# One transfer for both token tiles and the identity, small row transfers behind it, and fewer zero products

## The edit

The identity and the two epsilon columns move to the end of the constants; the constants and `X` become neighbours in one tile `KX`, so that identity, epsilons and both token tiles are contiguous in each partition, in device memory (`in_x`) as in SBUF. One transfer brings them, and one semaphore replaces three. GpSimd's two row transfers wait for that semaphore. The fills between and behind the turns go from 12 and 9 calls to 4 and 7; the 22 before them stay.

```diff
+HEAD = ("ident", "eps", "gn_eps")
...
-        X = sb("X", [P, 4, D])
+        KX = sb("KX", [P, NCONST + 4 * D])
+        KC = KX[:, 0:NCONST]
+        X = KX[:, NCONST:].rearrange("p (t d) -> p t d", d=D)
...
         def pe_start():
             pe.wait_ge(vector_done, at("fill zero"))
             pe_fill(22, ADR[:, 0:P])
-            pe.wait_ge(loaded["ident"], at("ident in"))
+            pe.wait_ge(loaded["x"], at("x in"))
             for t in range(2):
                 pe_turn_tile("mix0", t, XN1)
-                pe_fill((12, 9)[t], ADR[:, 0:P])
+                pe_fill((4, 7)[t], ADR[:, 0:P])
...
             for t in range(2):
-                act.wait_ge(loaded[f"x{t}"], at(f"x{t} in"))
-                act.wait_ge(loaded["ident"], at("ident in"))
+                act.wait_ge(loaded["x"], at("x in"))
                 act_rms("mix0", t, four(JK0[:, t, :]))
...
-            head = P + 3
+            tail = KPLAN[HEAD[0]][0]
...
-            first("x0", X[:, 0:1, :], T["x"][:, 0:1, :])
-            first("ident", KC[:, 0:head], T["const"][:, 0:head])
-            first("x1", X[:, 1:2, :], T["x"][:, 1:2, :])
+            first("x", KX[:, tail:NCONST + 2 * D], T["x"])
             first("colp", CP[:, :], T["colp"])
...
                 if i == 0:
-                    sp.wait_ge(loaded["x1"], at("x1 in"))
-                    first("const", KC[:, head:], T["const"][:, head:])
+                    sp.wait_ge(loaded["x"], at("x in"))
+                    first("const", KC[:, 0:tail], T["const"])
...
+            pool.wait_ge(loaded["x"], at("x in"))
             load("start", ALr, row("a_log"))
             load("start", DTr, row("dt"))
```

More of the change, by code:

```diff
@@ L65, in shape_constants @@
     late = ["carry"] + [f"pair{k}" for k in range(6)] + ["own_ident", "own_upto", "own_before", "spare"]
-    return {k: np.ascontiguousarray(c[k], dtype=np.float32) for k in [k for k in c if k not in late] + late}
+    order = [k for k in c if k not in HEAD and k not in late] + late + list(HEAD)
+    return {k: np.ascontiguousarray(c[k], dtype=np.float32) for k in order}
 def rope_constants():
@@ L184, in row_plan @@
     return out, at
-LOADS = ("x0", "x1", "ident", "colp", "const", "start", "mix_rows", "ctx", "ple0", "rel", "ple1", "even", "bias", "odd", "rows0", "rows1", "gates", "wide", "cols0", "cols1")
+LOADS = ("x", "colp", "const", "start", "mix_rows", "ctx", "ple0", "rel", "ple1", "even", "bias", "odd", "rows0", "rows1", "gates", "wide", "cols0", "cols1")
 CPLAN, NCOL = column_plan()
@@ L245, in build @@
         gate_rows = nc.dram_tensor("gate_rows", (2, 2, 2, KT, P), F32, kind="Internal").ap()
-        X = sb("X", [P, 4, D])
+        KX = sb("KX", [P, NCONST + 4 * D])
+        KC = KX[:, 0:NCONST]
+        X = KX[:, NCONST:].rearrange("p (t d) -> p t d", d=D)
         HT = sb("HT", [P, KT, 512])
         ring = sb("ring", [P, RING, SLOT])
-        KC = sb("KC", [P, NCONST])
         CP = sb("CP", [P, NCOL])
@@ L2500, in build @@
         F["left"] = [F["left"][:, j] for j in range(4)]
-        assert NCONST >= KPLAN["carry"][0] + 1024
+        assert KPLAN[HEAD[0]][0] >= KPLAN["carry"][0] + 1024
         def cup_pair(i, p):
@@ L3803, in tokens @@
         return np.ascontiguousarray(v[0].reshape(2, P, -1).transpose(1, 0, 2))
-    return {"W": W, "colp": colp, "rowp": np.ascontiguousarray(rowp), "const": np.concatenate(list(CONST.values()), 1),
+    return {"W": W, "colp": colp, "rowp": np.ascontiguousarray(rowp), "const": np.concatenate([v for k, v in CONST.items() if k not in HEAD], 1),
             "adaT": np.ascontiguousarray(f["w_ada_2"][0].T[0:36 * P].reshape(36, P, D).transpose(1, 0, 2).reshape(P, -1)),
             "crow": np.concatenate([f["c_2"][0].reshape(-1), f["c_ctx_2"].reshape(-1)])[None, :],
-            "x": tokens(f["x"]), "ctx": tokens(f["ctx_2"]),
+            "x": np.concatenate([CONST[k] for k in HEAD] + [tokens(f["x"]).reshape(P, -1)], 1), "ctx": tokens(f["ctx_2"]),
             "pT": np.ascontiguousarray(f["p"][:, 0].transpose(0, 2, 1).reshape(2, 2, P, SEQ).transpose(0, 2, 1, 3).reshape(2, P, 512)),
```

## The computation

```python
def rmsnorm(x, g, eps=NORM_EPS):
    xf = x.astype(jnp.float32)
    y = xf * lax.rsqrt(jnp.mean(xf * xf, -1, keepdims=True) + eps)
    return (y * g.astype(jnp.float32)).astype(x.dtype)

for i in range(DEPTH):
    h = rmsnorm(x, norm_mix_g[i])
    if i % 2 == 0:
        proj = h @ even_w_in[e]          # and the recurrent mixers on proj
        ...
    else:
        mix = chunk_band_attention(h, ...) @ attn_w_out[o]
    x = x + mix
    hf = rmsnorm(x, norm_ffn_g[i])
    x = x + jnp.square(jax.nn.relu(hf @ mlp_w1[i])) @ mlp_w2[i]
    x = x + rmsnorm(p[i] @ ple_w_proj[i], ple_norm_g[i]) * jax.nn.sigmoid(x @ ple_w_gate[i])
```

## Where the time went without the edit

| what | value |
|---|---|
| median of three runs | 1968.71 us |
| time of the profiled execution | 1969.65 us |
| its span in the profile | 1967.9 us |
| TensorE matmul busy | 1932.4 us (98%) |
| TensorE weight load busy | 1377.8 us (70%) |
| VectorE busy | 1229.5 us (62%) |
| ScalarE busy | 392.1 us (20%) |
| chain that ended last, by engine | TensorE 90%, VectorE 8%, ScalarE 1% |
| mean granted TensorE clock | 0.998 |

### Its profile

One profiled execution on the slowest core, in us unless ns is written; L12 is line 12 of the kernel. 1 busy time (PEld: TensorE's weight loads), 2 busy tenths in 40 slices (PEclk: granted clock), 3 DMA queues, 4 the chain that ended last, 5 costly groups with the idle time before them and its releaser, 6 DMA issues.

```text
span 1967.9 us, 26312 instructions
## 1 busy us (share of the span) xinstructions
PE 1932.4 (98%) x11442; PEld 1377.8 (70%) x11442; DVE 1229.5 (62%) x1736; ACT 392.1 (20%) x813; POOL 34.3 (2%) x65
## 2 busy tenths in 40 slices
PE   9999999999999999999999999999999999999998
PEld 8886669844675896448854558888874466669973
DVE  4545748775547697835435876455555667836776
ACT  3323020001215100042113732111110112421110
POOL 0000000000000000000000000000000000000000
PEclk9999999999999999999999999999999999999999
DMA  6444955654443655433151012222224452224442
GB/s 256 188 157 187 348 204 193 225 224 165 188 176 125 217 207 222 194 129 118 59 214 43 1 43 81 91 86 86 86 86 157 179 209 107 86 86 172 172 169 88
DMA packets 27364, 296.26 MB, mean 151 GB/s; under 512 B 3232, under 2 KB 3648, under 8 KB 10352
## 3 DMA queue, kind: packets, MB, share of 16 engines
q1 hardware_dynamic: 19728, 261.83, 35.2%
q0 software_dynamic: 7520, 32.74, 4.7%
HBM read 293.48 MB, written 1.08 MB: 150 GB/s over the span
## 4 chain that ended last, share of the span: by engine, by line
PE 90%; DVE 8%; ACT 1%; issue 1%; DVEq 0%; ACTq 0%
PE bank L347 88%; DVE small L884 1%; PE bank L710 1%; DVE arena L905 1%; PE bank L808 0%; DVE arena L506 0%; DVE arena L721 0%; DVE arena L664 0%; ACT arena L842 0%; DVE arena L879 0%; DVE arena L898 0%; DVE arena L1133 0%; DVE arena L620 0%; DVE arena L2709 0%; DVE HT L2579 0%
## 5 line engine op out<-in xcount | busy, mean ns | idle before, releaser
L347 PE MATMUL bank<-arena 64*64 64x64 f32 (+8 forms) x4592 | 645.4, 321 | 12.2 <-DVE arena L506 2.4
L347 PEld LDWEIGHTS bank<-arena 128*128 128x128 f32 (+3 forms) x4592 | 439.7, 168 | 197.8 <-issue 158.8
L347 PE MATMUL bank<-HT,ring 128*128 128x128 f32 (+1 forms) x2400 | 393.0, 323 | 2.5 <-DVE arena L2853 1.3
L347 PEld LDWEIGHTS bank<-HT,ring 128*128 128x128 f32 x2400 | 349.8, 191 | 41.4 <-issue 12.0
L347 PE MATMUL bank<-ring,arena 128*128 128x512 f32 (+1 forms) x594 | 261.4, 593 | 0.0
L347 PEld LDWEIGHTS bank<-ring,arena 128*128 128x128 f32 (+1 forms) x594 | 111.5, 190 | 135.5 <-issue 135.2
L347 PE MATMUL bank<-ring,HT 128*128 128x512 f32 (+1 forms) x480 | 189.4, 552 | 1.0 <-ACT HT L2062 0.8
L347 PE MATMUL bank<-arena,ring 128*128 128x128 f32 (+4 forms) x1158 | 187.2, 322 | 0.0
L347 PEld LDWEIGHTS bank<-arena,ring 128*128 128x128 f32 (+3 forms) x1158 | 165.4, 189 | 15.1 <-issue 2.0
L347 PEld LDWEIGHTS bank<-ring,HT 128*128 128x128 f32 x480 | 85.4, 190 | 97.8 <-issue 94.6
L719 ACT ACTIVATE arena<-bank 128x512 f32<-128x512 f32 (+2 forms) x101 | 54.5, 568 | 363.5 <-PE bank L347 363.2
(11 more groups left out here) (335 smaller groups left out, 1606.4 us busy)
## 6 DMA issues: line engine op xcount, KB each, us to landing
ring<-in_W SPq DMA_DIRECT2D x111, 2048.0 KB, 7.8
arena<-in_adaT POOLq DMA_DIRECT2D x36, 512.0 KB, 5.0
arena<-in_W SPq DMA_DIRECT2D x5, 2048.0 KB, 11.8
ring<-in_W SPq DMA_DIRECT2D x6, 1536.0 KB, 8.7
ring<-in_W SPq DMA_DIRECT2D x4, 1024.0 KB, 9.2
arena<-in_rel POOLq DMA_DIRECT2D x1, 2048.0 KB, 9.8
arena<-in_rpb POOLq DMA_DIRECT2D x1, 2048.0 KB, 9.8
arena<-gate_rows POOLq DMA_DIRECT2D x1, 2048.0 KB, 14.9
```

The source lines that it names most:

```text
L347: return nc.tensor.matmul(out_, lhsT, rhs, start=start, stop=stop, skip_group_check=True)
```

## Expected

The prediction took TensorE to bound the kernel, the opening included; twenty matmul records fewer at 0.112 us each gave 1968.7 - 2.2 = 1966.5 us, with a range of 1964.6 to 1968.5 us.

## Timing with the edit

Run time stayed within half a per cent, up by 0.21%.

The changed kernel takes 1972.57 us (median of 12 runs), the kernel before beside it 1968.15 us: a ratio of 1.0021, 95% interval 1.0013 to 1.0028. It is slower by 4.4 us. The profiled execution has a span of 1970.5 us (1972.27 us by its time), that of before 1967.9 us (1969.65 us).

What follows compares the result with a forecast made beforehand.

Steps and rivals of the forecast that it cites:

- The opening: Before the mixing stage: twenty fewer records in TensorE's queue save 2.2 us, with the single transfer landing at about 5.7 us.
- Late data, the feared way to a slower kernel: Opening: single transfer lands only at 10.5 us, the mixing stage starts 1.4 us later than before, 1970.1 us in all.
- As TensorE paces all behind it, the end moves as much: From the mixing stage to the end: the 2.2 us won at the start carry through whole, giving 1966.5 us.
- the sum: Whole kernel: 1968.7 us before, less 2.2 us for twenty records at 0.112 us each, gives 1966.5 us.

## Afterwards

### Why the prediction was wrong

**The main cause.** The changed kernel is slower by 0.21% (1972.57 against 1968.15 us) because cutting twenty matmul records from the start of TensorE's stream moved the later boundaries of its 16 KB instruction blocks by 40 instructions (20 matmuls and their weight loads) against the program. The move itself shows near 175 to 180 us, where idle time without any wait breaks a group of 48 products: behind 12 of them in all three traced kernels with the old number of records, behind 32 in all four with twenty fewer. Earlier in the program, one fetch now came behind a 2 MB weight transfer. TensorE stood still for 3.00 us at 117.88 us, and in the profiled execution ran the next products at half clock (granted clock 0.57 from 121 to 125 us, 8.85 us for a group that takes 7.17 us). The fewer products in the stream are enough: the kernel before with nothing but the fills cut took 1974.85 us, with a gap of 3.09 us at the same records. The changed kernel with all its fills back took 1968.17 us without a gap. With few but wide fills, which start the mixing stage about as late as before, it took 1973.35 us with a gap of 3.10 us. That the weight transfer is what the fetch waits for is shown by the changed kernel with that one transfer cut to a sixteenth: no gap, and 1967.97 us against 1969.74 us of the kernel before beside it.

On what the trace shows there, the Trainium skill's page "Runtime: NRT & Kernel Launch", section "Instruction fetch mechanics", states that the sequencer fetches 16 KB blocks of 256 instructions through a DMA queue of its own while it executes, and that crossing a boundary is "mostly hidden". The 16 KB packets of the instruction queue agree; "hidden" does not hold at this place, where the crossing cost 3.00 us. By an estimate with the Trainium skill's 256 instructions a block, the 90 packets of that queue hold 23,040, and the trace of the changed kernel has as many records of TensorE (11,422 matmuls and 11,618 weight loads).

**The opening: right.** The forecast took 2.2 us out of TensorE's queue and had the single transfer land at 5.7 us. It landed at 5.71 us, and the mixing stage began at 12.93 instead of 14.90 us, 1.97 us earlier. The small difference is the first weight block, forecast by about 12 us and there at 12.8 us; TensorE waited a moment for it. Both halves of the change are needed for this gain: with the old transfers and the cut fills the block lands near 14.8 us and the stage starts at 14.91 us; with the new transfers and the old fills it starts at 14.83 us.

**Late data, the feared way to a slower kernel: did not come.** The single transfer had everything in SBUF in good time. The kernel got slower 105 us later, in a stage that the change does not touch.

**"As TensorE paces all behind it, the end moves as much": this step failed.** The gain was intact at 113.23 us (1.91 us ahead of the kernel before) and gone at 121.26 us (1.31 us behind). Moving a stage earlier was harmless in itself: the changed kernel with the weight transfer cut starts at 12.88 us and has no gap, and with 12 and 9 fills, most of them little, the stage starts at 13.96 us and there is no gap either (1968.57 us). What the sum left out is that the products also have a length as instructions. A matmul record of zeros costs 0.112 us as work; with its weight load it also has a place in the stream, and so sets where the later blocks are cut.

**The sum as it should have been**, from the two profiled executions: -1.97 us at the start, +3.28 us up to the group behind the gap, +0.43 us by 190 us, +0.74 us near 205 us. That makes 2.5 us to the slow side, which is also the difference between runs of the two kernels at the same mean clock of 0.998 (1971.1 against 1968.6 us). Half clock comes on top: the mean granted clock over all runs is 0.9972 in the changed kernel and 0.9980 in the kernel before, by estimate 1.6 us of 1970 us. The 4.1 us in all are near the 4.4 us between the medians. Of the two small terms, the one near 205 us belongs to the shorter stream: the group there takes 1.92 us in all three kernels with the old number of records, and 2.62 to 2.91 us in all four with twenty fewer. The other is mostly the idle time within the 48 products (1.44 against 1.06 us), which spreads too much to say so: 0.45 to 1.06 us in the three kernels, 0.51 to 1.78 us in the four.

**What stays open.** The half clock isn't tied to the gap in every execution. In the profile of the kernel with few, wide fills the clock stayed up right behind its gap and fell at 189.5 and again at 244 us; without any gap, the kernel before, the one with little fills and the one with the weight transfer cut each had one such stretch near 186 to 187 us, and the changed kernel with all fills back none. Only the mean over all runs goes with the gap: the granted clock is 0.9972 to 0.9973 in the three kernels that have it, and 0.9979 to 0.9984 in those that don't. So the gap is shown to cost its 3 us; that it brings more half clock is seen on average, and not why. It is not shown either why the fetch, with the weight transfer cut, still started 2.1 us after that transfer's issue instead of 0.95 us, when twenty records last only 0.5 us there. Nor do the records tell on which DMA engine the instruction packet waited; that it was served after 88 packets of the weight block is what they show. The Trainium skill's page "DMA: Bandwidth & Descriptors", section "Queues, rings and completion order", says that a DMA engine goes round its queues and drains a whole packet, typically 9 to 17 descriptors, before it switches. A wait of some microseconds behind 16 KB pieces agrees with that; no run here shows the order on one engine.

### What to carry to other kernels

A long unrolled program has two measures, the time of its work and the length of its instruction stream. Whoever removes or adds instructions at the front shifts every later block boundary, so after such a change look for new idle time of the sort "issue" on the busiest engine, and for a packet of the instruction queue that starts within it or shortly before it. Where a gain is small (here 1.97 us), test it with the same number of instructions and less work in them, or with the same work in fewer instructions, before the gain or loss is put down to the work.

### What the runs showed of the hardware

- An instruction fetch can wait behind a data transfer: a 16 KB fetch packet started 0.95 us after the issue of a 2 MB weight transfer when it came with the first packets, 5.1 to 5.3 us after it when it came behind them (three kernels with the short stream), and 2.1 us after it with that transfer cut to 128 KB. In the three kernels TensorE's next product started about 2.4 us after the fetch packet.
- TensorE runs through its stream fast where products are small: 176 records of 64 x 64 products with their weight loads took 4.65 us, and the fetch that started at 118.4 us was too late for a stream that ran dry at 117.88 us.
- The end of an instruction block moves with the number of instructions ahead of it: twenty records fewer at the start moved the idle time at one crossing by twenty records, from 12 to 32 of 48.
- An idle time of 3.0 us can be followed by about 3 us at 1.2 GHz (the granted clock was 0.57 over four microseconds), but need not be: it was 1.00 from 117 to 126 us in the kernel with few, wide fills.
- One contiguous transfer of 1,089 KB was in at 5.71 us, while the two tiles in transfers of 512 KB, with a 65.5 KB transfer between them and two small row transfers beside them, were complete at 8.5 us.
